# A two-layer hybrid trunk in split fp32r: chunk-by-chunk waits, tile-by-tile turning and a reordered router on one Trainium2 core

**Trace summary.** The page is one execution under the profiler, slowest core; times in us unless marked ns, Lnnn a source line. Parts: engine busy times, 40 slices in busy tenths (PEclk is TensorE's granted clock), DMA queues, the critical chain, the costliest instruction groups (busy, mean ns, idle before and its releaser), DMA issues.

```text
span 1278.3 us, 16296 instructions
## 1 busy us (share of the span) xinstructions
PE 1231.1 (96%) x5838; PEld 1017.6 (80%) x5838; DVE 952.4 (75%) x1092; ACT 843.7 (66%) x913; POOL 234.8 (18%) x117
## 2 busy tenths in 40 slices
PE   6999999999999988999999999999999999999996
PEld 6787788888887776888888888888888888888885
DVE  5696644333453474998989889889889889889896
ACT  6436654443466573777777777777777777777775
POOL 5562236555433300020000000000000000000110
PEclk9999999999999999999999999999999999999999
DMA  7443369655433307899999999999999999999991
GB/s 266 161 162 118 111 232 337 225 176 187 165 134 137 129 1 290 289 406 421 398 411 354 390 387 363 393 406 348 406 381 352 410 390 356 397 375 359 408 368 36
DMA packets 55246, 371.81 MB, mean 291 GB/s; under 512 B 6512, under 2 KB 6784, under 8 KB 12800
## 3 DMA queue, kind: packets, MB, share of 16 engines
q1 hardware_dynamic: 51968, 359.21, 73.7%
q0 software_dynamic: 3168, 11.54, 2.2%
q10 hardware_dynamic: 32, 0.02, 0.0%
HBM read 355.52 MB, written 15.20 MB: 290 GB/s over the span
## 4 chain that ended last, share of the span: by engine, by line
PE 90%; DVE 4%; ACT 3%; issue 2%; DMA 1%; SPq 0%; DVEq 0%; ACTq 0%
PE ps L1436 28%; PE ps L1438 28%; PE ps L1437 28%; PE ps L1725 2%; DVE scratch L1034 1%; ACT scratch L674 1%; DVE x_lo L890 1%; PE ps L1555 1%; DVE w_lo L863 1%; PE ps L1518 1%; PE ps L1699 0%; PE ps L1565 0%; PE ps L1463 0%; DMA bf_rows<-b_f 0%; ACT w_hi L532 0%
## 5 line engine op out<-in xcount | busy, mean ns | idle before, releaser
L1152 DVE TENSOR_TENSOR w_lo<-raw,w_hi 128x2048 fp32r<-128x2048 f32 x261 | 594.9, 2290 | 69.4 <-ACT w_hi L748 69.0
L748 ACT ACTIVATE w_hi<-raw 128x2048 fp32r<-128x2048 f32 x261 | 498.8, 1919 | 74.2 <-PE ps L1438 73.9
L1436 PE MATMUL ps<-w_hi,x_hi 128*128 128x512 f32 x1152 | 456.9, 397 | 1.7 <-DVE x_lo L890 1.1
L1438 PE MATMUL ps<-w_hi,x_lo 128*128 128x512 f32 x1152 | 450.3, 391 | 0.0
L1437 PE MATMUL ps<-w_lo,x_hi 128*128 128x512 f32 x1152 | 449.3, 390 | 0.0
L1438 PEld LDWEIGHTS ps<-w_hi,x_lo 128*128 128x128 f32 x1152 | 216.6, 188 | 46.3
L1436 PEld LDWEIGHTS ps<-w_hi,x_hi 128*128 128x128 f32 x1152 | 216.8, 188 | 45.2 <-issue 1.9
L1437 PEld LDWEIGHTS ps<-w_lo,x_hi 128*128 128x128 f32 x1152 | 216.9, 188 | 43.1
L1334 POOL TENSOR_TENSOR w_lo<-raw,w_hi 128x640 fp32r<-128x640 f32 (+2 forms) x70 | 173.4, 2479 | 262.6 <-ACT w_hi L532 262.5
L863 DVE TENSOR_TENSOR w_lo<-raw,w_hi 128x1408 fp32r<-128x1408 f32 (+3 forms) x73 | 136.8, 1883 | 113.7 <-ACT w_hi L532 113.7
L532 ACT ACTIVATE w_hi<-raw 128x2048 fp32r<-128x2048 f32 (+2 forms) x73 | 133.7, 1851 | 60.5 <-PE ps L1438 33.0
(11 more groups left out here) (202 smaller groups left out, 772.7 us busy)
## 6 DMA issues: line engine op xcount, KB each, us to landing
raw<-moe_stream SPq DMA_DIRECT2D x264, 1024.0 KB, 7.5
raw<-pre_stream SPq DMA_DIRECT2D x67, 1024.0 KB, 4.9
xs<-y_sb SPq DMA_DIRECT2D x16, 512.0 KB, 9.0
xhat<-xs POOLq DMA_DIRECT2D x7, 512.0 KB, 11.5
ys<-y_sb POOLq DMA_DIRECT2D x7, 512.0 KB, 9.0
h<-x SPq DMA_DIRECT2D x1, 1024.0 KB, 5.0
out<-xhat SPq DMA_DIRECT2D x4, 256.0 KB, 3.3
cst<-consts SPq DMA_DIRECT2D x1, 600.0 KB, 9.2
```

What stands on the lines that cost most here:

```text
L748: nc.scalar.activation(w_hi[:, (PRE + m) % SPLIT, :], raw_at(s, UNIT), ACT.Copy).then_inc(hi_made, 1)
L1152: nc.vector.tensor_tensor(w_lo[:, i, :], raw_at(s, UNIT), w_hi[:, i, :].bitcast(F32), ALU.subtract).then_inc(lo_made_dve, 1)
L1436: pe.matmul(dst, xh, wh, start=first, stop=False)
L1438: return pe.matmul(dst, xl, wh, start=False, stop=last)
```

**Starting point.**

- median of 3 runs: 1280.67 us (1279.21 to 1281.22)
- the profiled execution's own time: 1280.06 us
- its span in the profile: 1278.3 us, mean granted TensorE clock 0.992
- PE busy: 1231.1 us, 96%
- DVE, ACT, POOL busy: 952.4, 843.7, 234.8 us
- chain that ended last, by engine: PE 90%, DVE 4%, ACT 3%, issue 2%, DMA 1%
- DMA: 371.81 MB, mean 291 GB/s

**Computes.**

```python
# x: (1, 256, 1024) float32; 16 heads of 64; D_FF = 2816; 8 experts, 2 chosen per token
h = x
h = h + mixer_a(rms_norm(h, a_norm), w_in, w_out, cos, sin)     # indexer picks 64 keys per query, rotary
h = h + swiglu(rms_norm(h, ffn_norm[0]), w_gate_up, w_down)     # dense
k, v, F = shared_kv(h, kv_norm, w_kv, b_f)                      # F = cumsum(log_sigmoid(forget logits))
h = h + mixer_b(rms_norm(h, b_norm), w_q, w_out, k, v, F)       # causal, logits + F[t] - F[s]
hn = rms_norm(h, ffn_norm[1])
top_vals, top_idx = lax.top_k(hn @ w_router, 2)
combine = sum(one_hot(top_idx) * softmax(top_vals))             # (tokens, 8)
for e in range(8):
    h = h + combine[:, e:e+1] * swiglu(hn, w_gate_up[e], w_down[e])
out = rms_norm(h, final_norm)
```

**Change tried.** It consists of these parts:

- Waits on `spread_lo` ahead of a projection or the dense gate-up block are set for each chunk instead of for four, and for a narrow block for each chunk instead of for all eight.
- The spreads of the residual behind both output projections and behind the dense layer go tile by tile (`spread_by_tile`), each tile behind its own residual add.
- A narrow block's product is turned back inside the next block (`turn_tail`, after the first 12 matmuls of its first unit), for the router right behind it; the second half of the router's spread is turned between chunks 3 and 4 of the router's product.
- The squares of norm 3 are made in quarters between the spreads' halves.
- At the start, the gains load ahead of `x` and have a semaphore of their own, `b_f` loads after the first three units, and the first unit is split between the spread's halves.
- In block 3, ACT makes the split of the next unit behind the indexer's ReLUs instead of ahead of them.
- In the routing, the choice and the first expert's pick come ahead of the gates.

Left out below are renamed counts and semaphores, and the same square helper in the last norm.

```diff
@@ -100,7 +100,7 @@
 STEPS = HEADS + SPREAD_LAG
 AHEAD = 3
 
-ROUTE_EXP, ROUTE_CHOSEN, ROUTE_STEPS, ROW_STEPS = 6, 11, 19, 37
+ROUTE_EXP, ROUTE_CHOSEN, ROUTE_STEPS, ROW_STEPS = 7, 10, 19, 37
 COMBINES = (6, 7, 8, 9)
 CONSTS = 5 * P + LOG + 4 * HD + 6 * EXPERTS
 ZEROED = 4
@@ -412,7 +412,9 @@
 
         def block_ready(eng, b, t):
 
-            if t == 0:
+            if b in TAILS:
+                eng.wait_ge(tail_turned, T * TAILS.index(b) + t + 1)
+            elif t == 0:
                 eng.wait_ge(tile0_done, b + 1)
             else:
                 eng.wait_ge(used, units_of(b)[-1] + 1)
@@ -461,6 +463,7 @@
         @block.sync
         def _(sp):
             sp.dma_start(ident, consts[:, 0:P]).then_inc(ident_landed, 16)
+            sp.dma_start(gains[:, :], gain_cols).then_inc(gains_landed, 16)
             sp.dma_start(h[:, :, :], x[0].rearrange("(t p) d -> p t d", p=P)).then_inc(x_landed, 16)
 
             def load(u):
@@ -475,12 +478,11 @@
                 if n <= PRE:
                     sp.wait_ge(lo_made_pool, n)
 
-            sp.dma_start(gains[:, :], gain_cols).then_inc(small_landed, 16)
-            sp.dma_start(bf_rows[:, :], b_f.partition_broadcast(P)).then_inc(small_landed, 16)
             for u in range(RING_PRE):
                 if u == 2:
                     sp.dma_start(cst[:, P:], consts[:, P:]).then_inc(consts_landed, 16)
                 load(u)
+            sp.dma_start(bf_rows[:, :], b_f.partition_broadcast(P)).then_inc(small_landed, 16)
             for u in range(RING_PRE, PRE):
                 split_done(u - RING_PRE + 1)
                 load(u)
@@ -538,9 +540,14 @@
                 nc.scalar.activation(unused[:, fetched[0]:fetched[0] + 1], ident[:, 0:1], function)
                 fetched[0] += 1
 
+            def square_quarter(t, c):
+                cols = slice(c * HALF, (c + 1) * HALF)
+                nc.scalar.activation(xhat[:, t, cols], h[:, t, cols], ACT.Square,
+                                     accum_out=quarter_sums[:, t, c:c + 1]).then_inc(squares, 1)
+
             def norm(n):
 
-                for t in range(T):
+                for t in range(T if n != 3 else 0):
                     nc.scalar.activation(xhat[:, t, :], h[:, t, :], ACT.Square,
                                          accum_out=ssq[:, 2 * n + t:2 * n + t + 1]).then_inc(squares, 1)
                 act.wait_ge(mean_made, n + 1)
@@ -552,7 +559,7 @@
                 for j in rounds:
                     act.wait_ge(spread_turned, round_no(s, j))
                     if s == 0 and j == 0:
-                        act.wait_ge(small_landed, 32)
+                        act.wait_ge(gains_landed, 16)
                     for c in chunks_of(s, j):
                         src = ps[:, spread_bank(s, j), (c % 2) * SEQ:(c % 2 + 1) * SEQ]
                         g = SPREAD[s]
@@ -617,8 +624,7 @@
                         if b + 1 in NORM_BEHIND:
                             fetch_table(ACT.Sqrt)
                     else:
-                        n = TAILS.index(b) + 1
-                        act.wait_ge(tail_product, n)
+                        act.wait_ge(used, first + 1)
                         width = WIDTH[BLOCKS[b][0]]
                         nc.scalar.activation(tailT[0:width, :], ps[0:width, bank_of(b, 0), 0:SEQ], ACT.Copy).then_inc(tail_copied, 1)
                         if b == 0:
@@ -626,11 +632,19 @@
                             fetch_table(ACT.Exp)
                     if s:
                         spread(s, (0, 1))
+                    if b == B_OUT_B[-1]:
+                        for t in range(T):
+                            act.wait_ge(*evict_of(b - 1, t))
+                            square_quarter(t, 0)
                     if b == B_FORGET + 1:
                         forget()
                     if b - 1 in TURNING:
                         turn_out(b - 1)
                     after_block(b)
+                    if b == B_OUT_B[-1]:
+                        for t in range(T):
+                            act.wait_ge(*evict_of(b, t))
+                            square_quarter(t, 1)
                     if s:
                         spread(s, (2, 3))
                     if b in NORM_BEHIND:
@@ -638,7 +652,7 @@
                         norm(NORM_BEHIND[b])
                         if b in BEFORE_ROUTING:
                             fetch_table(ACT.Exp)
-                    if b not in BEFORE_ATTENTION + BEFORE_ROUTING:
+                    if b not in BEFORE_ATTENTION + BEFORE_ROUTING + (3,):
                         use(last)
                     if b == 3:
                         for i in range(IDX_HEADS):
@@ -647,6 +661,7 @@
 
                                 act.wait_ge(score_step, 2 * (i - 1))
                             nc.scalar.activation(relu[:, i % 2, :], ps[:, 6 + i % 2, 0:LOG], ACT.Relu).then_inc(relu_done, 1)
+                        use(last)
 
             def forget():
 
@@ -689,8 +704,10 @@
 
             act.wait_ge(ident_landed, 16)
             fetch_table(ACT.Sqrt)
-            spread(0)
-            for u in range(AHEAD - 1):
+            spread(0, (0, 1))
+            hi(0)
+            spread(0, (2, 3))
+            for u in range(1, AHEAD - 1):
                 hi(u)
             act.wait_ge(x_landed, 16)
             norm(0)
@@ -866,6 +881,10 @@
             def norm(n):
                 c = 2 * n
                 dve.wait_ge(squares, 2 * (n + 1))
+                if n == 3:
+                    dve.wait_ge(squares, 10)
+                    nc.vector.tensor_tensor(ssq[:, 6:8], quarter_sums[:, :, 0], quarter_sums[:, :, 1], ALU.add).then_inc(sum_made, 1)
+                    dve.wait_ge(sum_made, 1)
                 nc.vector.tensor_scalar(ms[:, c:c + 2], ssq[:, c:c + 2], 1.0 / D, EPS, ALU.mult, ALU.add).then_inc(mean_made, 1)
                 dve.wait_ge(std_made, n + 1)
                 nc.vector.reciprocal(rstd[:, c:c + 2], std[:, c:c + 2]).then_inc(rstd_made, 1)
@@ -1059,9 +1079,11 @@
                         spread((SPREAD_A, SPREAD_B)[k], [spread_round(n)])
 
             steps = Count(max_step)
-            dve.wait_ge(small_landed, 32)
-            spread(0)
-            for u in range(AHEAD - 1):
+            dve.wait_ge(gains_landed, 16)
+            spread(0, (0, 1))
+            lo(0)
+            spread(0, (2, 3))
+            for u in range(1, AHEAD - 1):
                 lo(u)
             norm(0)
             lo(AHEAD - 1)
@@ -1124,23 +1146,15 @@
             for t in range(T):
                 route.by(nc.vector.max(r_top[:, t, :], r_in[:, t, :]))
             dve.wait_ge(route_step, route.n)
-            link(nc.vector.tensor_scalar(r_neg, r_top[:, :, 0], -1.0, None, ALU.mult))
+            link(nc.vector.tensor_copy(r_rep[:, :, 0:2], r_top[:, :, 0:2]))
+            route.by(nc.vector.tensor_scalar(r_neg, r_top[:, :, 0], -1.0, None, ALU.mult))
             assert route.n == ROUTE_EXP
-            route.by(nc.vector.tensor_copy(best_rep[:, :, 0:1], r_top[:, :, 0:1]))
-            link(nc.vector.tensor_copy(r_rep[:, :, 0:2], r_top[:, :, 0:2]))
             for t in range(T):
                 route.by(nc.vector.match_replace(r_out[:, t, :], r_rep[:, t, :], r_in[:, t, :], -TAKEN))
             dve.wait_ge(route_step, route.n)
             link(nc.vector.tensor_scalar(chosen, r_out[:, :, 0:EXPERTS], -TAKEN / 2, None, ALU.is_gt))
             assert route.n == ROUTE_CHOSEN
-
-            dve.wait_ge(route_exp, 2)
-            link(nc.vector.tensor_tensor(gate, r_exp, chosen, ALU.mult))
-            link(nc.vector.tensor_reduce(r_den, gate, AX_X, ALU.add))
-            link(nc.vector.reciprocal(r_inv, r_den))
-            for t in range(T):
-                route.by(nc.vector.tensor_scalar(gate[:, t, :], gate[:, t, :], r_inv[:, t:t + 1], None, ALU.mult))
-            dve.wait_ge(route_step, route.n)
+            route.by(nc.vector.tensor_copy(best_rep[:, :, 0:1], r_top[:, :, 0:1]))
 
             dve.wait_ge(route_cum, 1)
             link(nc.vector.tensor_copy(slot, ps[:, 6, 0:16].rearrange("p (t n) -> p t n", t=T)))
@@ -1164,7 +1178,18 @@
                     ins = nc.vector.tensor_scalar(pick[:, t, :], iota1, slot[:, t, col], chosen[:, t, col],
                                                   ALU.is_equal, ALU.mult)
                     ins.then_inc(pick_made, 1)
-                nc.vector.tensor_copy(expert_gate, gate[:, :, col]).then_inc(pick_made, 1)
+                if e:
+                    nc.vector.tensor_copy(expert_gate, gate[:, :, col]).then_inc(pick_made, 1)
+
+            def gates():
+
+                dve.wait_ge(route_exp, 2)
+                link(nc.vector.tensor_tensor(gate, r_exp, chosen, ALU.mult))
+                link(nc.vector.tensor_reduce(r_den, gate, AX_X, ALU.add))
+                link(nc.vector.reciprocal(r_inv, r_den))
+                for t in range(T):
+                    route.by(nc.vector.tensor_scalar(gate[:, t, :], gate[:, t, :], r_inv[:, t:t + 1], None, ALU.mult))
```

(65 more changed lines are left out.)

**After the run.** Faster: a run takes 0.67% less time than it did.

The change took the kernel from 1280.41 us to 1271.34 us (medians of four runs each): a ratio of 0.9933, 95% interval 0.9920 to 0.9945, or 9.1 us. Four more runs of the same kernel on another chip gave 1270.13 us against 1279.98 us, a ratio of 0.9921 (0.9904 to 0.9938).

What follows compares the result with a forecast made beforehand. PE, busy for 96% of the span, was taken to bound the kernel. Gaps removed ahead of the first expert product summed to 12.1 us, or 0.9%, giving 1268.5 us, with 1264.5 to 1274 in 8 of 10 cases.

Steps and rivals of the forecast that it cites:

- the start: Kernel start: tail product begins about 3 us sooner, but block 1 needs POOL's part of unit 1; 1.9 us less.
- the forget logits: Narrow forget product: PE's wait for the copied tail (2.6 us) and half clock behind it (1.6 us) go; 4.2 us less.
- the router: Routing: half the router's product made earlier, the norm and a table load on ACT then bound it; 2.2 us less.
- the indexer: Indexer: the ReLUs stand behind a 1.80 us split and PE waits 2.2 us for them; 1.8 us less.
- the key projection: Key projection: PE waits there too, but only 0.4 us.
- Behind the dense layer: Spread behind the dense layer: four x_lo precede the first product where one would do; 1.2 us less.
- the output projection: Output projection of layer A: only one tile is turned under the last add; 0.4 us less.
- choosing before the gates gives little: Routing: little gain, since DVE still owes gates and two splits before making the first tokens' x_lo; no size given.
- strongest way to slower: Behind each stage: small gaps hold PE at half clock, seventy matmuls give back 14 us, 1284 us; slower given 0.03.

**Why the prediction was right, and which of its steps were off.**

The forecast was 1268.5 us with a range of 1264.5 to 1274, by adding up gaps of TensorE that the change takes away: 12.1 us, in seven terms. The measured time was 1271.34 us, 9.1 us less than before. The direction, the range and the reason, gaps ahead of the experts, held. The sum was a third too large: the terms for the start, the forget logits and the router were too large, by 4.9 us together, and those for the indexer and the key projection too small, by 1.2 us, which hid part of it.

The main cause of the outcome is that two waits on ScalarE's queue came off TensorE's path: 3.2 us at the narrow product of the forget logits and 2.7 us in the indexer, of the 8.2 us by which the experts' first product began sooner. With the forget logits' product alone turned back at once, as before the change, TensorE waited 2.67 us for ScalarE's copy, ran at half clock behind it, and reached the experts 4.1 us later, and the kernel took 1274.8 us instead of 1271.3; this is more than 3.2 us because the half clock lasted 5.9 us there, against 3.3 us in the kernel before. With the weight split alone put back ahead of the indexer's ReLUs it reached them 2.6 us later, and the kernel took 1273.7 us. The parts that the change is named after, the waits chunk by chunk, carry 2.05 us between block 2 and the experts: 1.2 us behind the dense layer, 0.7 us at the key projection, and 0.1 us in the routing. The turning tile by tile and the router's product in two halves were not undone alone; what they give is not separated.

- **Start, forecast 1.9 us less: failed, 0.6 us more in the first profile.** The forecast saw rightly that GpSimd's part of unit 1 would hold block 1 (it ended at 16.53 us, block 1 began at 16.67). But its own two numbers, a first product at 17.9 us and this part done at 16.41 us, are 1.5 us apart and not 1.9, and 1.2 us came. The narrow product was to begin 3 us sooner and began 1.3 us sooner (11.35 against 12.68 us); it ended 2.9 us sooner because it ran at full clock this time. What the forecast left out is that the narrow product then leaves an idle stretch of 2.3 us, and that the clock falls behind it: eight matmuls 0.43 us apart instead of 0.23 us, 1.6 us. With the gap filled by needless transposes block 2 began at 28.16 us and not 29.61. But two profiles with the change's own start, and a third with coarser waits, began it at 28.0 to 28.15 us too, with the slow stretch falling on the narrow product, where it only fills the wait. So against the one profile of the kernel before (29.00 us) the start gives 0.9 us or costs 0.5 us by where the slow stretch falls, and the kernel doesn't choose; whether the kernel before has two starts as well is open. The Trainium skill (TensorE: Matmul & The Clock Gate, Part 1) says that the gate judges TensorE's activity on a beat of its own that doesn't begin with the kernel, so that the point of change differs from run to run; the two cases with the same instructions agree with that.
- **Indexer, forecast 1.8 us less: 2.7 us.** The step took the length of one split. But the split delayed the ReLU pair too, and TensorE's two gaps, 1.6 and 0.6 us, went together. The other 0.5 us is mostly pace: behind the gaps the heads' products began 0.85 us apart (57.90, 58.75, 59.60, 60.45 us), after the change 0.75 us (53.92, 54.66, 55.42, 56.16 us). With the split put back the stage took 32.01 us, as before the change, and not 29.35.
- **Behind the dense layer 1.2 us and at the output projection 0.4 us: 1.4 us together; key projection 0.4 us: 0.65 us.** The first two held; the third was small and came out larger.
- **Forget logits, forecast 4.2 us less: 3.2 us.** The block behind the narrow product ended 3.9 us sooner against the start of that product, close to the forecast. The missing step is the next dependency: TensorE then had to wait 0.42 us for the forget sums, since ScalarE's way to them (two weight splits, then two table loads) had become only 1.1 us shorter.
- **Router, forecast 2.2 us less: 0.85 us.** Up to the turned logits it held, 2.0 us against the start of block 16: half the product was done early, and a table load on ScalarE, 1.28 us, set the pace. The Trainium skill (ScalarE: Activation LUTs, What ACT_TABLE_LOAD costs) gives about 1283 ns for the load itself; the trace agrees. What failed is "choosing before the gates gives little": it costs. The gates used to run on VectorE while TensorE counted places. Moved behind the pick, they leave VectorE idle for 1.33 us and still have to be made, in 1.0 us, before the two weight splits that the first expert needs: from the choice to those splits VectorE took 3.83 us instead of 2.40 us. With the gates moved back alone, it took 2.41 us and the experts began 0.7 us sooner; then the gather on TensorE was next in line. Some of the 1.4 us is clock and not order: TensorE counted at half clock in the change's profile (pairs of matmuls 0.43 us apart) and at full clock in the other two (0.22 to 0.23 us), which by these rows is an estimated 0.6 us of VectorE's idle time.

The strongest way to slower that was named was that finer waits leave small gaps which hold TensorE at half clock behind each stage, for 14 us. That did not come. With the finer waits the granted clock was 1.00 from 349 to 400 us and wide matmuls were 0.23 us apart, behind the dense layer and through the query and key projections. Half clock cost 1.6 us at the start, behind a gap that an earlier product left, and made the counts of the routing slow; on the other side the slow stretch behind the forget product (3.3 us long before, 1.6 us of it lost) went.

**What to carry to other kernels.**

Look for work that stands in an in-order queue in front of something that the busiest engine waits for: a weight split in front of eight ReLUs and a narrow product turned back too early were worth 2.7 and 3.2 us here, and finer waits 2 us. Starting a product earlier gains nothing where the next one hangs on another engine, and a gap left in its place can be paid for twice, in waiting and in clock. Before moving small operations off a path, see whether they now run inside a wait: the gates (1.0 us) did, and behind the pick VectorE first idled 1.33 us and then made them.

**What the runs showed of the hardware that was not expected.**

With the same instructions at the start (but for the waits by four chunks in one of the six profiles), the slow stretch of TensorE fell in three profiles on the matmuls behind a 2.3 us gap (0.43 us each, granted clock 0.61 to 0.62 in that stretch) and in three others on the narrow product (18 or more of its 24 matmuls, 0.21 us each), which moves block 2 by 1.5 us. In the latter the record of the granted clock said 1.00 from 11.3 to 14.4 us while the matmuls took 0.21 us instead of 0.115 us, so there the distance between matmuls is the better witness; in the profile of the kernel before, the record had the slow narrow product right, at 0.62. The seventh profile, with the gap filled, had no slow stretch there. Undoing a part can move a slow stretch as well as the wait that was meant: with the forget product turned back at once the half clock lasted 5.9 us, and 3.3 us in the kernel before, which had the same wait. The gather of the same 32 matmuls took 5.39 us at a mean granted clock of 0.69 and 6.73 us at 0.55.
